# Moving a PSUM eviction of ScalarE one work item later, behind a weight split

## What was changed

In ScalarE's program, the eviction of g_merge tile j // 2 - 1 is moved from even items j (2, 4, ..., 30) to odd items (3, 5, ..., 31), where it stands behind the weight split of that item. The 16th eviction, at item NI + 1, stays. Instructions, counts and data are the same; only ScalarE's order differs.

```diff
                 if j < NI and j % 2:
                     hi(S_MERGE + j // 2 + 4)
-                if 2 <= j < NI and j % 2 == 0:
-                    s = S_MERGE + j // 2 - 1
-                    evac(s, mg[:, s - S_MERGE, :], ACT.Tanh, scale=0.5)
+                    if j >= 3:
+                        s = S_MERGE + j // 2 - 1
+                        evac(s, mg[:, s - S_MERGE, :], ACT.Tanh, scale=0.5)
                 if j == NI:
```

## The program it belongs to

```python
proj = h @ w_in[l]
(q, k_c, v_c, k_s, v_s, k_w, v_w, g_nsa, u_conv, g_merge) = jnp.split(proj, split_points, axis=-1)
y_attn = nsa_attention(q, k_c, v_c, k_s, v_s, k_w, v_w, g_nsa, ...) @ w_attn_br[l]
y_conv = conformer_conv(u_conv, ...)
g_a, g_b = jnp.split(jax.nn.sigmoid(g_merge), 2, axis=-1)
x = x + (g_a * y_attn + g_b * y_conv) @ w_out[l]
```

## Where the time went without the edit

| | before |
|---|---|
| measured, median of 3 runs (us) | 1425.77 (1424.8 to 1426.07) |
| profiled execution, its own time (us) | 1424.8 |
| its span (us) | 1423.1 |
| TensorE (PE) busy | 1400.9 us, 98% |
| TensorE weight loads (PEld) busy | 1155.8 us, 81% |
| VectorE (DVE) busy | 769.5 us, 54% |
| ScalarE (ACT) busy | 597.9 us, 42% |
| GpSimd (POOL) busy | 602.8 us, 42% |
| PE in the stretch 155 to 317 us | 160.16 of 162.00 us |

### Profiler output for the unedited kernel

How to read it: one execution, slowest core, us unless ns; L and a number is a source line. 1 busy time by engine, 2 the same in 40 slices (tenths; PEclk the granted TensorE clock), 3 DMA queues, 4 the chain that set the end, 5 groups by cost and what they waited for, 6 DMA issues and landing times.

```text
span 1423.1 us, 20849 instructions
## 1 busy us (share of the span) xinstructions
PE 1400.9 (98%) x7644; PEld 1155.8 (81%) x7644; DVE 769.5 (54%) x1507; ACT 597.9 (42%) x1026; POOL 602.8 (42%) x318
## 2 busy tenths in 40 slices
PE   7999999999999999999999999999999999999997
PEld 6878777778898888888878978878898888888886
DVE  4796775555676665667784768532463323231211
ACT  5321555554345454543222534575354444442221
POOL 8442222215525444444543479623344444444440
PEclk9999999999999999999999999999999999999998
DMA  6940110114534444445763141021213233223221
GB/s 197 202 118 31 60 60 30 31 31 123 177 115 134 154 140 147 133 133 157 221 188 101 60 118 60 31 60 30 89 60 118 88 103 103 88 88 104 82 82 59
DMA packets 186693, 146.15 MB, mean 103 GB/s; under 512 B 21481, under 2 KB 185555, under 8 KB 186624
## 3 DMA queue, kind: packets, MB, share of 16 engines
q1 hardware_dynamic: 185056, 144.85, 34.3%
q0 software_dynamic: 512, 0.25, 0.1%
q10 hardware_dynamic: 1056, 0.10, 0.1%
HBM read 143.08 MB, written 2.10 MB: 102 GB/s over the span
## 4 chain that ended last, share of the span: by engine, by line
PE 90%; DVE 5%; DMA 2%; ACT 1%; issue 1%; SPq 0%; POOL 0%; DVEq 0%; ACTq 0%
PE ps L2018 27%; PE ps L2020 26%; PE ps L2019 26%; PE ps L2418 2%; PE ps L2164 2%; PE ps L2248 1%; PE ps L2231 1%; PE ps L2149 1%; DVE ps L1328 1%; DMA ada<-in_ada_w 1%; DVE ps L1673 1%; DMA raw<-in_w_in 1%; PE ps L2475 1%; PE ps L2445 1%; DVE h_lo L1338 1%
## 5 line engine op out<-in xcount | busy, mean ns | idle before, releaser
L776 POOL TENSOR_TENSOR w_lo<-raw,w_hi 128x1024 fp32r<-128x1024 f32 (+2 forms) x224 | 517.2, 2310 | 745.4 <-ACT w_hi L830 464.3
L2018 PE MATMUL ps<-h_hi,w_hi 128*128 128x512 f32 (+1 forms) x1344 | 508.8, 379 | 4.8 <-DVE h_lo L1415 2.1
L2020 PE MATMUL ps<-h_hi,w_lo 128*128 128x512 f32 (+1 forms) x1344 | 496.9, 370 | 0.0
L2019 PE MATMUL ps<-h_lo,w_hi 128*128 128x512 f32 (+1 forms) x1344 | 496.3, 369 | 0.0
L2018 PEld LDWEIGHTS ps<-h_hi,w_hi 128*128 128x128 f32 x1344 | 253.2, 188 | 69.2 <-issue 18.1
L2020 PEld LDWEIGHTS ps<-h_hi,w_lo 128*128 128x128 f32 x1344 | 253.2, 188 | 43.5
L2019 PEld LDWEIGHTS ps<-h_lo,w_hi 128*128 128x128 f32 x1344 | 253.5, 189 | 40.3 <-issue 0.5
L830 ACT ACTIVATE w_hi<-raw 128x1024 fp32r<-128x1024 f32 (+2 forms) x136 | 133.5, 983 | 277.2 <-PE ps L2020 273.6
L1093 ACT ACTIVATE w_hi<-raw 128x1024 fp32r<-128x1024 f32 x88 | 93.2, 1059 | 222.5 <-PE ps L2020 222.5
L2018 PE MATMUL ps<-g_hi,w_hi 128*128 128x512 f32 (+1 forms) x380 | 145.0, 381 | 0.0
L2020 PE MATMUL ps<-g_hi,w_lo 128*128 128x512 f32 (+1 forms) x380 | 144.3, 380 | 0.0
(11 more groups left out here) (354 smaller groups left out, 1718.0 us busy)
## 6 DMA issues: line engine op xcount, KB each, us to landing
ada<-in_ada_w SPq DMA_DIRECT2D x48, 512.0 KB, 4.0
raw<-in_w_in SPq DMA_DIRECT2D x22, 1024.0 KB, 5.2
raw<-in_ffn_w_up SPq DMA_DIRECT2D x22, 1024.0 KB, 5.1
raw<-in_w_up SPq DMA_DIRECT2D x22, 1024.0 KB, 5.0
raw<-in_ffn_w_down SPq DMA_DIRECT2D x8, 896.0 KB, 6.1
raw<-in_w_down SPq DMA_DIRECT2D x8, 896.0 KB, 4.8
raw<-in_w_in SPq DMA_DIRECT2D x16, 256.0 KB, 4.4
raw<-in_w_out SPq DMA_DIRECT2D x4, 1024.0 KB, 5.7
```

The source lines that it names most:

```text
L776: pool.tensor_tensor(w_lo[slot % 4][:, 0:nk, :], part[:, :, slot % 2 * P:(slot % 2 + 1) * P], w_hi[slot % 4][:, 0:nk, :].bitcast(F32), ALU ...
L2018: pe.matmul(out_ap, w, x, start=first, stop=False, **kw)
L2019: pe.matmul(out_ap, w, xl, start=False, stop=False, **kw)
L2020: return pe.matmul(out_ap, wl, x, start=False, stop=last, **kw)
```

## Measured

| | before | after |
|---|---|---|
| measured, median (us) | 1425.5 (1424.77 to 1426.07) | 1433.1 (1431.16 to 1435.64) |
| profiled execution, its own time (us) | 1424.8 | 1433.78 |
| its span (us) | 1423.1 | 1432.0 |
| PE busy (us) | 1400.9 | 1406.0 |

The account below looks back on a forecast made before the run. The prediction took TensorE to set the end, busy 160.16 of 162.00 us in the changed stretch. Waits of 5.6 us plus some 0.1 signalling for each of six, less 1.3, gave about 4.9: 1430.5 us, between 1427.8 and 1432.6.

Parts of the forecast that it names:

- The sum of the waits: TensorE's tiles in steps 4, 8, 12, 18 and 20 wait for the bank: 5.6 us, plus some 0.1 signalling per wait.
- A sixth: The tile of step 6: its wait for the bank was put at about nothing.
- What VectorE gives back: TensorE's 1.3 us wait for VectorE in step 5 should take back that much of step 4's loss.
- The step that failed: In the changed stretch, a wait added to TensorE moves the end unless a later wait takes it back: about 4.9 us.
- The case for no change: VectorE runs late in the first items, swallowing most of steps 4 and 8's losses; 1.5 to 2 us remain; chance 0.19.
- The alternative that the odd items as such had become too long for ScalarE: A follow-up run's rival: late exponentials and copies in odd items keep 5 us and more of the loss; no chance given.

## Looking back

### Why the prediction was right in its direction and too small

**The main cause.** The moved eviction frees a PSUM bank so late that TensorE waits for it: 6.0 us in five tiles (2.2, 2.0, 0.4, 0.5 and 0.9 us), the same in two traces of the changed kernel. With the eviction left in the odd item but put ahead of the weight split, the waits shrank to 1.26 and 1.05 us and the time to 1.25 us above the kernel before (ratio 1.0008, 0.9999 to 1.0017). So most of the cost is the 0.95 us of split ahead of the eviction; the later item alone leaves waits of 2.3 us and a loss that the runs cannot tell from none.

**The sum of the waits: right.** The prediction took the split's start, added split and eviction, and subtracted the time at which the tile had started before: 5.6 us, and 0.6 for signalling. Measured: 6.0. It named the five tiles that wait and their order of size; with 0.1 us of signalling added, each came out within 0.05 us of its figure. A sixth, priced at about nothing, did not wait.

**What VectorE gives back: right.** In the step behind the first long wait TensorE had waited 1.3 us for VectorE anyway. With the change that wait is gone, so the 1.3 us were taken back as predicted.

**The step that failed: a wait of TensorE was priced as its own length.** The sum, 4.9 us, let the matmuls behind a wait run at the pace of before. They did not: in each of the three traces that hold both waits of 2 us (two of the changed kernel, one with only those two left), the granted clock fell to 0.50 behind one of the two, and the half tile there took 4.24 to 4.38 us where it takes 2.8 at full clock: 1.4 to 1.6 us for each fall. With TensorE kept computing through the two long waits, by matmuls that nothing reads, and the tile starting no earlier, the kernel took 1430.2 us against 1434.1 for the changed kernel timed beside it: 3.9 us between the medians, 3.1 between the means. In the traces the stage with the waits filled lost 5.2 us, and the stage of the changed kernel 6.6 and 6.8 us with one fall in each. The fall of the clock is the term that the prediction put at nothing without a reason, and it put the time, 1433.1, above the range, which ended at 1432.6. The kernel with the filled waits came to 4.1 us over before, close to the 4.9 predicted for waits alone.

**A small term that was missed.** The last moved eviction, 0.57 us, stands ahead of ScalarE's copies at the end of the stage, and the first tile behind the stage ends 0.46 us later for it. The prediction looked only at tiles that wait for a bank. Against it, later waits of TensorE for VectorE's sums were 0.7 us with the change, and 1.3 and 1.7 in two traces of the kernel before.

**The ledger.** 6.0 for the waits, less 1.3 in the step behind the first long wait, plus 0.46 at the end of the stage, less 0.6 to 1.0 later: 4.2 to 4.6 us, where the kernel with the filled waits shows 4.1. The remaining 3.0 to 3.8 us of the changed kernel's 7.6 to 8.0 are, by the kernel with the filled waits, the price of letting TensorE pause; at 1.4 to 1.6 us each that would be about two falls in a typical execution. The granted clock of whole executions points the same way: on average 0.9938 in eleven of the changed kernel and 0.9956 in eight with the waits filled, which over 1433 us is 2.6 us of full clock, between one and two falls (an estimate). Each trace showed one in this stage, so how often both pauses bring one is not shown.

**The other side.** The case for no change, that waits which came anyway would swallow the losses of steps 4 and 8, held for 1.3 us and no more. The alternative that the odd items as such had become too long for ScalarE fell: with 13 of the 15 evictions still moved, and only the two that cause the long waits put back, the loss was 3.2 us (1.7 to 4.7), of which 1.8 us are three short waits and 0.46 the end of the stage; the cause of the rest stays open.

The Trainium skill, "Trainium Kernel Development and Optimization", section "Performance Expectations", calls matmul busy time a bad metric of how close a kernel is to its limit. The trace agrees: TensorE's busy time rose from 1400.9 to 1406.0 us with 7644 matmuls in both, at 98% of the span each time.

### What to carry to other kernels

Before an eviction is moved within an engine's order, find the matmul that next needs its bank and subtract: end of the eviction in its new place, less the start of that matmul. Where the result is a pause of some 2 us on an otherwise busy TensorE, add a possible fall of its clock, here 1.4 to 1.6 us each, or fill the pause with work that needs no new bank. And compare the granted clock of several stretches before two traces are subtracted: two traces of the same kernel differed by 2.5 us of span, with two falls of the clock in one and none in the other, the last 8 us aside, where it falls in both.

### What the runs showed of the hardware

The waits repeat to 0.01 us, the falls of the clock do not. Behind pauses of 2.0 to 2.2 us in this stage the granted clock fell to 0.50 in three of six cases; behind pauses of 0.4 to 1.3 us in this stage it never did. A fall lasted 6 to 8 matmuls of 128x512, started 0.43 us apart and not 0.23, after which the clock was back at 1.00 by itself. Falls also came at three other places, always the same ones, in some executions and not in others: near 21 us behind a pause of 1.9 us (six of eight traces of all kernels here), near 147 us behind 32 matmuls of 31 columns with a pause of 0.46 us among them (five), and near 990 us behind 24 matmuls of one column (three). At the first two it fell in the kernel before as well as after.

The Trainium skill, "TensorE: Matmul & The Clock Gate", section "Part 1: The HAM clock gate (the "warmup" mystery)", says that TensorE's clock has two levels, 1.2 and 2.4 GHz, that it sits at the lower one by default and is raised by activity, and that the number of slow matmuls varies between runs of one kernel. The traces agree: 0.50 and 1.00 are what full stretches show, and in two executions of the changed kernel the fall came behind step 4 with six matmuls slowed throughout, and behind step 8 with seven.
